# High and low parts of the last 64 keys side by side in one stationary operand

## The diff under test

The high and the low part of the last 64 keys are copied side by side into a tile `h_tail` by GpSimd, so one stationary operand of 128 columns holds both. A product with the weights' high part then yields high rows 0 to 63 and low rows 64 to 127; the product with the weights' low part is added to rows 0 to 63. The low rows are not added in `values`: they stay in rows 64 to 127 of the last value tile, the transposed probabilities of those keys are copied into both halves of `pt`, and `attend` contracts over 128 rows.

```diff
+        h_tail = at("h_tail", [128, KT, 2, KEYS - 512], F32R, W + 8192 * RING)
...
                 pool.wait_ge(h_ready, KT)
+                for i in range(2):
+                    pool.tensor_copy(h_tail[:, :, i], h[:, :, i, 512:KEYS]).then_inc(tail_ready, 1)
...
                         for m in range(5):
-                            rows = slice(0, 128 if m < 4 else KEYS - 512)
-                            act.activation(v[rows, m], bank[rows, V_BANK[m]], ACT.Copy).then_inc(v_ready, 1)
+                            act.activation(v[:, m], bank[:, V_BANK[m]], ACT.Copy).then_inc(v_ready, 1)
...
                         if n == 128:
-                            act.activation(pt[0:64, w % 2, 128:256], part[0:64, 128:256], ACT.Copy)
+                            for r in range(0, 128, 64):
+                                act.activation(pt[r:r + 64, w % 2, 128:256], part[0:64, 128:256], ACT.Copy)
...
-                            c = slice(128 * m, min(128 * m + 128, KEYS))
-                            out = bank[0:c.stop - c.start, V_BANK[m]]
+                            first, end = i == 0 and k == 0, i == FT - 1 and k == 1
+                            out = bank[:, V_BANK[m]]
+                            if m == 4:
+                                if first:
+                                    pe.wait_ge(tail_ready, 2)
+                                both = h_tail[:, 2 * i + k].rearrange("p c n -> p (c n)")
+                                if end:
+                                    pe.matmul(out[0:KEYS - 512], h_tail[:, 2 * i + k, 0], lo[:, k], start=False, stop=False)
+                                last = pe.matmul(out, both, hi[:, k], start=first, stop=end)
+                                if not end:
+                                    last = pe.matmul(out[0:KEYS - 512], h_tail[:, 2 * i + k, 0], lo[:, k], start=False, stop=False)
+                                continue
+                            c = slice(128 * m, 128 * m + 128)
                             for e, (a, b) in enumerate(((0, hi), (1, hi), (0, lo))):
-                                last = pe.matmul(out, h[:, 2 * i + k, a, c], b[:, k], start=i == 0 and k == 0 and e == 0,
-                                                 stop=i == FT - 1 and k == 1 and e == 2)
+                                last = pe.matmul(out, h[:, 2 * i + k, a, c], b[:, k], start=first and e == 0, stop=end and e == 2)
...
                         for m in range(2):
-                            r = slice(0, 128 if m == 0 else 64)
-                            last = pe.matmul(out, v[r, 3 + m, 128 * j:128 * j + 128],
-                                             pt[r, w % 2, 128 * m:128 * m + 128], start=m == 0, stop=m == 1)
+                            last = pe.matmul(out, v[:, 3 + m, 128 * j:128 * j + 128],
+                                             pt[:, w % 2, 128 * m:128 * m + 128], start=m == 0, stop=m == 1)
```

More of the change, by code:

```diff
@@ L261, in layer @@
             sem(n) for n in ("q_halved", "q_added", "q_squared", "q_summed", "q_rooted", "q_rstd", "q_ready"))
-        v_ready, u_ready, d_summed = sem("v_ready"), sem("u_ready"), sem("d_summed")
+        tail_ready, v_ready, u_ready, d_summed = sem("tail_ready"), sem("v_ready"), sem("u_ready"), sem("d_summed")
         zeroed, nb_ready = sem("zeroed"), sem("nb_ready")
```

## What the kernel has to compute

```python
h = rmsnorm(x, g_attn) * (1 + scale1) + shift1        # modulation from c @ w_ada
z = h @ w_in
u, q, k, v = jnp.split(z, [D_FOURIER, D_FOURIER + D_NA, D_FOURIER + 2 * D_NA], axis=-1)
...
    s = jnp.einsum('bqhd,brqkhd->bqhrk', qi, kc) * scale + bias[None]
    p = jax.nn.softmax(s.reshape(b, GRID_W, h, kh * WIN_COLS), axis=-1)
    ...
    return jnp.einsum('bqhrk,brqkhd->bqhd', p, vc)
...
mix = jnp.concatenate([rmsnorm(f_out, g_fout), rmsnorm(a_out, g_aout)], axis=-1) @ w_o
x = x + gate1 * mix
# then the modulated SwiGLU feed-forward block
```

## Where the time went without the edit

| | |
|---|---|
| time, median of 3 runs | 396.06 us (394.82 to 397.62) |
| profiled execution | 394.39 us, its span in the profile 392.6 us |
| spans of the 8 cores | 385.3 to 392.6 us |
| TensorE matmul busy | 363.9 us, 93% |
| ScalarE busy | 212.9 us, 54% |
| VectorE busy | 255.1 us, 65% |
| GpSimd busy | 66.5 us, 17% |
| 108.3 to 121.3 us: TensorE busy, DMA share | 13.00 us of 13.00, 0.67 |
| 121.3 to 131.0 us | 8.76 us of 9.70, 0.90 |
| 131.0 to 143.0 us | 11.46 us of 12.00, 1.00 |
| 143.0 to 153.3 us | 10.30 us of 10.30, 0.98 |
| 153.3 to 158.0 us | 1.72 us of 4.70, 0.96 |
| 158.0 to 220.0 us | 61.91 us of 62.00, 0.38 |

### One profiled run, no edit

The page is one execution under the profiler, slowest core; times in us unless marked ns, Lnnn a source line. Parts: engine busy times, 40 slices in busy tenths (PEclk is TensorE's granted clock), DMA queues, the critical chain, the costliest instruction groups (busy, mean ns, idle before and its releaser), DMA issues.

```text
span 392.6 us, 6158 instructions; the slowest of 8 cores (385.3 to 392.6 us)
## 1 busy us (share of the span) xinstructions
PE 363.9 (93%) x2404; PEld 321.8 (82%) x2404; DVE 255.1 (65%) x465; ACT 212.9 (54%) x406; POOL 66.5 (17%) x54
## 2 busy tenths in 40 slices
PE   0997989998999997999999969999999999999996
PEld 0994668777777564698879759999999999999996
DVE  2844318517775341484346998999999877599622
ACT  4844449723422214466776666966777776485400
POOL 0000000392000206413400001522223322000000
PEclk9999999999999999899999988999999999999999
DMA  7989995998778899222444642787777777739500
GB/s 182 358 253 308 336 333 178 278 340 262 241 245 235 288 322 350 108 74 87 133 190 132 212 141 97 222 225 227 234 230 218 232 227 231 225 114 355 166 12 20
DMA packets 21053, 84.63 MB, mean 216 GB/s; under 512 B 2448, under 2 KB 4128, under 8 KB 17824
## 3 DMA queue, kind: packets, MB, share of 16 engines
q1 hardware_dynamic: 20688, 81.98, 66.2%
q0 software_dynamic: 336, 2.26, 1.7%
HBM read 83.44 MB, written 0.79 MB: 215 GB/s over the span
## 4 chain that ended last, share of the span: by engine, by line
PE 65%; DMA 23%; DVE 6%; ACT 3%; SPq 2%; issue 1%; DVEq 0%; ACTq 0%
PE bank L1106 27%; DMA ada<-in_w_ada 22%; PE bank L1108 11%; PE bank L1030 4%; PE bank L1196 4%; PE bank L1003 3%; PE bank L1183 2%; PE bank L1098 2%; PE bank L1156 2%; PE bank L1224 2%; PE bank L1105 1%; DVE w_lo L715 1%; ACT m L522 1%; DMA vec<-in_vec_t 1%; PE bank L1209 1%
## 5 line engine op out<-in xcount | busy, mean ns | idle before, releaser
L1106 PE MATMUL bank<-h,w_hi 128*128 128x388 f32 (+1 forms) x384 | 113.7, 367 | 0.0
L715 DVE TENSOR_TENSOR w_lo<-w_raw,w_hi 128x1024 fp32r<-128x1024 f32 x76 | 90.4, 1219 | 24.6 <-ACT w_hi L469 24.6
L469 ACT ACTIVATE w_hi<-w_raw 128x1024 fp32r<-128x1024 f32 x90 | 90.9, 1048 | 12.2 <-DMA w_raw<-in_weights 12.1
L1108 PE MATMUL bank<-h,w_lo 128*128 128x194 f32 (+1 forms) x336 | 85.8, 255 | 0.0
L1106 PEld LDWEIGHTS bank<-h,w_hi 128*128 128x128 f32 x384 | 70.8, 193 | 0.8 <-issue 0.8
L1108 PEld LDWEIGHTS bank<-h,w_lo 128*128 128x128 f32 x336 | 65.6, 195 | 0.0
L462 POOL TENSOR_TENSOR w_lo<-w_raw,w_hi 128x1024 fp32r<-128x1024 f32 x14 | 37.6, 2693 | 128.0 <-ACT w_hi L469 128.0
L1106 PE MATMUL bank<-act_hl,w_hi 128*128 128x384 f32 x176 | 50.0, 358 | 0.0
L1108 PE MATMUL bank<-act_hl,w_lo 128*128 128x192 f32 x168 | 42.1, 250 | 0.0
L1003 PE MATMUL bank<-ada,silu_pad 128*32 128x512 f32 x192 | 25.6, 621 | 8.6 <-DMA ada<-in_w_ada 7.6
L1106 PEld LDWEIGHTS bank<-act_hl,w_hi 128*128 128x128 f32 x176 | 32.5, 188 | 0.0
(11 more groups left out here) (161 smaller groups left out, 670.4 us busy)
## 6 DMA issues: line engine op xcount, KB each, us to landing
w_raw<-in_weights SPq DMA_DIRECT2D x90, 512.0 KB, 4.8
ada<-in_w_ada SPq DMA_DIRECT2D x24, 1024.0 KB, 11.1
x_raw<-in_x_tok SPq DMA_DIRECT2D x12, 512.0 KB, 11.0
nb_s<-in_bias_s POOLq DMA_DIRECT2D x1, 1536.0 KB, 15.3
ts_raw<-in_tab_s SPq DMA_DIRECT2D x1, 768.0 KB, 9.7
own<-in_xt_own SPq DMA_DIRECT2D x1, 768.0 KB, 12.0
y_t<-y SPq DMA_DIRECT2D x8, 96.0 KB, 2.6
nb_p<-in_bias_p POOLq DMA_DIRECT2D x1, 384.0 KB, 17.3
```

Source lines behind the costliest of these rows:

```text
L469: act.activation(w_hi[s][:], w_raw[s][:], ACT.Copy).then_inc(w_hi_ready, 1)
L715: dve.tensor_tensor(w_lo[s][:], w_raw[s][:], w_hi[s][:].bitcast(F32), ALU.subtract).then_inc(w_ready["dve"], 1)
L1106: last = pe.matmul(out[:, 0:2 * n], w[0], both, start=start, stop=stop)
L1108: last = pe.matmul(out[:, 0:n], w[1], hi, start=False, stop=False)
```

## On the chip

Change in run time: -0.51%.

The changed kernel takes 393.86 us (median of 20 runs, 392.79 to 408.7) against 396.2 us (20 runs, 394.6 to 433.0) for the kernel before, measured beside it: ratio 0.9949, 95% interval 0.9935 to 0.9962, that is 2.0 us less (1.5 to 2.6). In some executions the cores of one die or of both show a lower granted clock and the time is some per cent longer; ratios and intervals leave these out.

A forecast was written before the change was run, and what follows sets the result against it. It took waits for modulation-weight loads to bound the values stage, and TensorE to bound values(0) and the attention prompt steps. -0.46 + 0.25 and perhaps -0.3 gave about -0.5 us: 395.6 us, range 393.8 to 397.4.

The forecast's parts named there:

- the sum: Whole kernel: -0.46 us and +0.25 us, and perhaps -0.3 us, together about -0.5 us.
- a term that the sum has with the other sign: Attention: the extra ScalarE copy, counted only in the last prompt step, adds about 0.25 us.
- Eight products leave TensorE, 8 x 0.23 = 1.8 us: Values stage, last 64 keys: three 512-column products per key step become two, eight fewer at about 0.23 us each.
- The six products after the first unit of the values stage mostly turn into longer waits for modulation weights: Values stage under the load pieces: 1.4 us less TensorE work should mostly become longer waits for the same loads.
- The two products of the first unit bring 0.46 us: values(0), ahead of the first load piece, where TensorE itself is the chain: two fewer products save 0.46 us.
- Perhaps 0.3 us where a load of modulation weights starts sooner: Values stage, modulation-weight loads: perhaps -0.3 us where a load starts sooner.
- The last extra probability copy costs about 0.25 us: Attention, four prompt steps: one more ScalarE copy of 0.26 to 0.27 us each, only the last step's counted, about 0.25 us.
- The doubled contraction depth of the later products costs nothing by columns streamed: Attention's later products, contracted over twice the depth: no added cost by columns streamed.

The follow-up runs named there:

- the attention part alone: Kernel before with the last value tile's rows 64 to 127 zeroed, probabilities copied into both halves, last prompt product over 128 rows: ratio 0.9956, -1.7 us.
- the values part alone: Changed kernel with the last prompt tile contracted over 64 rows, one probability copy, low-part product left out: ratio 0.9987 to the kernel before, -0.5 us.

## Looking back

### Why the prediction had the direction and not the source

The main cause of the measured 2.0 us (ratio 0.9949, 0.9935 to 0.9962) is in attention: the last prompt product, in which TensorE multiplies the probabilities of the last 64 keys with v, no longer changes the stationary operand from 128 rows to 64 and back. The stretch from the first to the last start of the prompt products went from 23.0 to 21.9 us on every core, 1.1 us net. With that edit alone, and the values stage untouched, the same 1.1 us appeared in the trace and the kernel took 0.9956 of its former time (0.9925 to 0.9987).

The prediction was 395.6 us, 0.5 us less than before, within 1%; 393.86 us came out, at the faster edge of its range of 393.8 to 397.4. That the range holds it, by 0.06 us, is luck: the gain was four times the sum, and more than half of it came from a term that the sum has with the other sign. Point by point:

- **Eight products leave TensorE, 8 x 0.23 = 1.8 us: held.** A key step of the last 64 keys takes 0.46 us after and 0.69 us before.
- **The six products after the first unit of the values stage mostly turn into longer waits for modulation weights: held in the main.** With 18 further products (4.1 us) left out of the last three values units the kernel stood at 0.9944 (0.9917 to 0.9972), no measurable gain over the 0.9949 of the change, and TensorE's wait for these weights rose from 4.7 to 8.2 us on the mean of the cores. The change's own rise, from 3.4 to 4.7 us, fits, but one pair of profiles does not show it: with the attention part alone, and all products in place, the wait was 5.1 us.
- **The two products of the first unit bring 0.46 us: neither shown nor refuted.** With the values part alone the kernel took 0.9987 of the time before (0.996 to 1.0013), -0.5 us with an interval that holds both 0 and -1.6 us.
- **Perhaps 0.3 us where a load of modulation weights starts sooner: not shown.** The last modulation product starts anywhere within 7 us on the cores of the kernel before (151.8 to 158.6 us), far more than that.
- **The last extra probability copy costs about 0.25 us: held.** In the changed kernel two copies of 0.27 us and the third of 0.29 us stand in the chain ahead of the last prompt product, and TensorE waits for it. That took about 0.2 us off the gain; the 1.1 us are what is left.
- **"The doubled contraction depth of the later products costs nothing by columns streamed": the step that failed.** True as far as it goes, but it priced the product and not its neighbours, and so put at nothing what was worth more than a microsecond. The attention part was put at +0.25 us and measured -1.1 us. The trace of the kernel before already had it: weight loads of equal rows followed each other after 0.11 us, while the 64-row one came after 0.31 us and the 128-row one behind it after 0.30 us. Each prompt step with its two changes of rows took 0.39 us more than without them. The prediction looked at the copy that it knew to be added on ScalarE and not at the timeline of the prompt products. Their median duration (275 ns with and without the change) hides the loss, though the mean by shape does not quite: 322 ns for the 64-row ones, 288 ns for the 128-row ones.

That it is the change of rows and not a slow 64-row product was shown by order alone: with every prompt product cut into column halves, the same sixteen 128-row and sixteen 64-row instructions took 25.5 us alternating and 24.4 us grouped.

The Trainium skill states this kind of loss in TensorEngine Tiling (Array Packing), section Key Properties: a change of tiling mode drains the engine. If a 64-row operand counts as another mode, it costs at its borders by that rule, and the trace agrees, with 0.31 us between loads at a border and 0.11 us elsewhere; that the wait is such a drain, no run here shows, and stationary operands of 64 columns between those of 128 showed no gap at such borders (0.23 us per product either way). The Trainium skill's page TensorE: Matmul & The Clock Gate, Part 3, on what overlaps, has LDWEIGHTS overlapping running products "only when row_grp differs", row_grp being the rows of the array that an instruction uses. Here loads of equal rows run 0.11 us apart beside the products, and the load with other rows is the one that is held, so the measurement decides; as the 64 rows lie within the 128, this measurement says nothing of operands on separate rows.

What stays open is the rest, about 0.9 us of the 2.0 (0.4 to 1.5 by the interval of the ratio). The first unit's 0.46 us would fit in it. Two kernels that both have the wide attention product and the full number of products, one without the paired operand and one with a product on zeros added, stood at 0.9956 and 0.9998 with intervals of about 0.3% to either side. The mean span of the eight cores, over the same runs, is a steadier measure: it is 2.0 us shorter for the changed kernel measured again on another chip, 1.7 us for the attention part alone, 0.8 us for the values part alone and 0.6 us with the product on zeros, each uncertain by about 0.7 us. So the eight products seem to bring some of the rest. But the second and the fourth of these kernels have the same attention and the same number of products and differ by 1.1 us, so it is not shown.

### What to carry to other kernels

When an instruction changes shape, look at the starts of the instructions on both sides of it, not only at its own duration: a short contraction between full ones can cost more than it saves. Padding it to the full rows with data that is there anyway, or with zeros, can be the faster product. And work taken off an engine that waits for a transfer in the same loop mostly comes back as waiting; the wait's row, averaged over the cores and over more than one profile, shows how much.

### What was not expected of the hardware

- A change of the stationary operand's rows, 128 to 64 or back, held the next weight load by 0.2 us (0.31 us after the load before it, against 0.11 us). It cost TensorE about 0.19 us between products of 128 columns (0.39 us for the two in a prompt step) and 0.14 us between products of 64 columns (1.1 us for eight changes more).
- A change in its columns does not show such a gap: in the values stage of the kernel before, stationary operands of 128 and of 64 columns, with 512 columns streamed, followed each other at one pace of 0.23 us, and each load ran beside the product before it.
